# Layer norm sums gathered on VectorE ahead of TensorE's ones matmuls

## What was changed

VectorE adds the four blocks of z of each of slabs 0 to 2 into one (`tmp` rows 1, 2, 9), and their four squares into one (rows 10, 11, 12), by a reduction over a transposed view. The ones matmuls over these six rows, and over the four blocks and squares of slab 3, all come after the last chunk. ScalarE's squares of a slab now wait for the gather of the slab before.

```diff
--- before.py
+++ after.py
@@ -67,7 +67,7 @@
         18: (70, (26,)), 19: (None, (27,)), 20: (71, (28,)), 21: (None, (29, 30)), 22: (None, (31,)), 23: (None, ())}
 
 CENTRE = (range(1, KB), tuple(k for k in range(1, KB) if k not in (2, 5, 8, 11, 14)))
-SUMS = {(2, 0): 0, (2, 3): 1, (3, 2): 2}
+ZG, SG = (1, 2, 9), (10, 11, 12)
 
 
 def slot_of(n):
@@ -122,7 +122,7 @@
     p_new = put("p_new", [128, 2, 128], f32, xr + 2 * NPG * 512)
     v_ring_x = put("v_ring_x", [128, VR - VP, 512], f32, xr + 2 * NPG * 512 + 1024)
     x_b = put("x_b", [128, KB, T], f32, xr)
-    ln_b = put("ln_b", [128, 9, NY], f32, xr)
+    ln_b = put("ln_b", [128, 13, NY], f32, xr)
     raw = put("raw", [128, RING, CK * CW])
     w_hi = put("w_hi", [128, RING, CK * CW], f32r)
     w_lo = put("w_lo", [128, RING, CK * CW], f32r)
@@ -180,7 +180,7 @@
     o_sb = put("o_sb", [128, 2, 512], f32, r5)
     o_new = put("o_new", [128, 2, 512], f32, r5 + 4096)
     o_mix = put("o_mix", [128, 2, 128], f32, r5 + 8192)
-    ln_a = put("ln_a", [128, 9, NQ], f32, r5)
+    ln_a = put("ln_a", [128, 13, NQ], f32, r5)
     q_t = put("q_t", [128, NH, T])
     rq = region(4 * DB * NH * 16)
     q_pad = put("q_pad", [128, DB, NH, 16], f32, rq)
@@ -265,6 +265,7 @@
         sa_t, sa_hi, sa_lo = sem("sa_t"), sem("sa_hi"), sem("sa_lo")
         shift_mm, shift_kept, shifted, prepared = sem("shift_mm"), sem("shift_kept"), sem("shifted"), sem("prepared")
         squared, part_mm, part_a, part_b, total_mm = sem("squared"), sem("part_mm"), sem("part_a"), sem("part_b"), sem("total_mm")
+        z_gathered, sq_gathered = sem("z_gathered"), sem("sq_gathered")
         mean_kept, var_done, sd_done, rstd_kept, rstd_mm = (
             sem("mean_kept"), sem("var_done"), sem("sd_done"), sem("rstd_kept"), sem("rstd_mm"))
         centred, scaled, normed, x1_hi, x1_lo = (
@@ -922,21 +923,22 @@
                 pe.wait_ge(g_free, 4 * (last_slab + 1))
                 pe.matmul(A[:, 0, 0:z.shape[2]], ones[:], z[:, 0, :], start=True, stop=True).then_inc(shift_mm, 1)
 
-            def sums(z, tmp, g, slab, round_):
+            def sums(z, tmp, slab, round_):
 
                 n = z.shape[2]
-                if g == 0:
-                    pe.wait_ge(shifted, 4 * round_ + 4)
-                    if round_:
-                        pe.wait_ge(total_mm, 2)
+                pe.wait_ge(z_gathered, 3 * (round_ + 1))
+                for g in range(3):
+                    pe.matmul(A[32 * g:32 * g + 32, 1, 0:n], ones[:, 0:32], tmp[:, ZG[g], :], start=True, stop=False)
+                pe.wait_ge(sq_gathered, 3 * (round_ + 1))
+                for g in range(3):
+                    pe.matmul(A[32 * g:32 * g + 32, 2, 0:n], ones[:, 0:32], tmp[:, SG[g], :], start=True, stop=False)
                 for q in range(4):
-                    if g:
-                        pe.wait_ge(g_free, 4 * (slab + g) + q + 1)
-                    mm = pe.matmul(A[32 * q:32 * q + 32, 1, 0:n], ones[:, 0:32], z[:, 4 * g + q, :], start=g == 0, stop=g == 3)
+                    pe.wait_ge(g_free, 4 * (slab + 3) + q + 1)
+                    mm = pe.matmul(A[32 * q:32 * q + 32, 1, 0:n], ones[:, 0:32], z[:, 12 + q, :], start=q == 3, stop=True)
                 mm.then_inc(part_mm, 1)
                 for q in range(4):
-                    pe.wait_ge(squared, KB * round_ + 4 * g + q + 1)
-                    mm = pe.matmul(A[32 * q:32 * q + 32, 2, 0:n], ones[:, 0:32], tmp[:, 5 + q, :], start=g == 0, stop=g == 3)
+                    pe.wait_ge(squared, KB * round_ + 12 + q + 1)
+                    mm = pe.matmul(A[32 * q:32 * q + 32, 2, 0:n], ones[:, 0:32], tmp[:, 5 + q, :], start=q == 3, stop=True)
                 mm.then_inc(part_mm, 1)
 
             def warm(count):
@@ -967,9 +969,7 @@
                     chunk(AO + 4 * s + c, SL_A + s, CK * c, 0, 7, mix_parts, NQ)
                     if s == 1 and c == 1:
                         shift_sum(z1q, SL_A, 0)
-                    if (s, c) in SUMS:
-                        sums(z1q, ln_a, SUMS[s, c], SL_A, 0)
-            sums(z1q, ln_a, 3, SL_A, 0)
+            sums(z1q, ln_a, SL_A, 0)
             totals(ln_a, NQ, 0)
             warm(6)
 
@@ -995,13 +995,7 @@
                     chunk(DN0 + DNC * s + c, SL_DN + s, CK * c, 0, FB - 1, h_parts, NY)
                     if s == 1 and c == 2:
                         shift_sum(z2, SL_DN, 1)
-                    if s == 1 and c == 16:
-                        sums(z2, ln_b, 0, SL_DN, 1)
-                    if s == 2 and c == 8:
-                        sums(z2, ln_b, 1, SL_DN, 1)
-                    if s == 3 and c == 8:
-                        sums(z2, ln_b, 2, SL_DN, 1)
-            sums(z2, ln_b, 3, SL_DN, 1)
+            sums(z2, ln_b, SL_DN, 1)
             totals(ln_b, NY, 1)
 
 
@@ -1335,7 +1329,7 @@
 
             def squares(z, tmp, g, slab, round_):
                 if g:
-                    act.wait_ge(part_mm, 8 * round_ + 2 * g)
+                    act.wait_ge(sq_gathered, 3 * round_ + g)
                 for q in range(4):
                     if g == 0:
                         act.wait_ge(shifted, 4 * round_ + q + 1)
@@ -1347,7 +1341,7 @@
 
                 n = tmp.shape[2]
                 par = (ln1_sb, ln2_sb)[round_]
-                act.wait_ge(part_mm, 8 * round_ + 7)
+                act.wait_ge(part_mm, 2 * round_ + 1)
                 act.activation(tmp[:, 3], A[:, 1, 0:n], ACT.Copy).then_inc(part_a, 1)
                 act.wait_ge(var_done, round_ + 1)
                 act.activation(ln_s[:, 3:6], ln_s[:, 0:3], ACT.Sqrt, bias=tiny[:, 15:16]).then_inc(sd_done, 1)
@@ -1837,7 +1831,7 @@
 
             def norm(z, tmp, blocks, round_, split):
                 n = tmp.shape[2]
-                dve.wait_ge(part_mm, 8 * round_ + 8)
+                dve.wait_ge(part_mm, 2 * round_ + 2)
                 dve.tensor_copy(tmp[:, 4], A[:, 2, 0:n]).then_inc(part_b, 1)
                 dve.wait_ge(total_mm, 2 * round_ + 1)
                 then(dve.tensor_scalar(ln_s[:, 0:3], A[:, 0, 0:3], 1.0 / (32 * D), None, ALU.mult))
@@ -1868,6 +1862,17 @@
                         scale(k + ahead)
                     if k >= 3 and k % 2:
                         lo(UP0 + k // 2 + 1)
+
+            def gather(z, tmp, g, slab, round_):
+                if g == 0:
+                    dve.wait_ge(shifted, 4 * round_ + 4)
+                else:
+                    dve.wait_ge(g_free, 4 * (slab + g + 1))
+                dve.tensor_reduce(tmp[:, ZG[g]], z[:, 4 * g:4 * g + 4].rearrange("p k t -> p t k"), AX.X,
+                                  ALU.add).then_inc(z_gathered, 1)
+                dve.wait_ge(squared, KB * round_ + 4 * g + 4)
+                dve.tensor_reduce(tmp[:, SG[g]], tmp[:, 5:9].rearrange("p k t -> p t k"), AX.X,
+                                  ALU.add).then_inc(sq_gathered, 1)
 
             def unshift_partial(k):
                 dve.wait_ge(shift_kept, 1)
@@ -1896,15 +1901,20 @@
                 if f == AO + 8:
                     for k in range(8, 12):
                         add_x(k)
+                    gather(z1q, ln_a, 0, SL_A, 0)
                 if f == AO + 9:
                     for k in range(8, 12):
                         unshift_partial(k)
                 if f == AO + 10:
                     for k in range(12, 16):
                         add_x(k)
+                if f == AO + 11:
+                    gather(z1q, ln_a, 1, SL_A, 0)
                 if f == AO + 12:
                     for k in range(12, 16):
                         unshift_partial(k)
+                if f == AO + 14:
+                    gather(z1q, ln_a, 2, SL_A, 0)
                 if f % 4 == 1:
                     s = (f - AO) // 4
                     for j in range(4):
@@ -1967,6 +1977,8 @@
                     c = n - DN0 - DNC
                     if c == 7:
                         unshift(z2, ln_b, 1)
+                    if c in (16, DNC + 8, 2 * DNC + 8):
+                        gather(z2, ln_b, c // DNC, SL_DN, 1)
                     if c in (9, 11, 13):
                         for k in range(4 + 2 * (c - 9), 8 + 2 * (c - 9)):
                             residual_shift(k)
```

## What the kernel has to compute

```python
def layer_norm(x, g, b):
    xf = x.astype(jnp.float32)
    mu = jnp.mean(xf, axis=-1, keepdims=True)
    var = jnp.mean(jnp.square(xf - mu), axis=-1, keepdims=True)
    y = (xf - mu) * lax.rsqrt(var + LN_EPS) * g.astype(jnp.float32) + b.astype(jnp.float32)
    return y.astype(x.dtype)

def trunk_layer(...):
...
    mix = jnp.einsum('bqm,md->bqd', jnp.concatenate([a, m], axis=-1), w_out)
    x = layer_norm(DEEPNORM_ALPHA * x + mix, ln1_g, ln1_b)
    f, conv_state = conv_ffn(x, conv_prefix, w_up, conv_w, conv_b, w_down)
    x = layer_norm(DEEPNORM_ALPHA * x + f, ln2_g, ln2_b)
...
```

## Where the time went without the edit

| | before |
|---|---|
| time, median of 3 runs (lowest to highest) | 1332.17 us (1331.63 to 1332.93) |
| span of the profiled execution, the only time its profile has | 1329.8 us |
| PE busy | 1302.4 us, 98% |
| DVE busy | 768.1 us, 58% |
| ACT busy | 598.2 us, 45% |
| mean granted TensorE clock | 0.996 of full speed |
| PE in the chain that ended last | 91% |

### Profiler output for the unedited kernel

How to read it: one execution, slowest core, us unless ns; L and a number is a source line. 1 busy time by engine, 2 the same in 40 slices (tenths; PEclk the granted TensorE clock), 3 DMA queues, 4 the chain that set the end, 5 groups by cost and what they waited for, 6 DMA issues and landing times.

```text
span 1329.8 us, 25440 instructions
## 1 busy us (share of the span) xinstructions
PE 1302.4 (98%) x9748; PEld 1210.7 (91%) x9748; DVE 768.1 (58%) x1263; ACT 598.2 (45%) x966; POOL 167.7 (13%) x281
## 2 busy tenths in 40 slices
PE   9999999999999999999999999999999999999995
PEld 8988677776679899999999999999999999999995
DVE  5658877774446685565566556556556445443434
ACT  4443322343334584555455465455455333333434
POOL 4510000023210220010001001001000500000002
PEclk9999999999999999999999999999999999999998
DMA  8868999989976365555555555555555655555552
GB/s 283 231 217 294 303 378 359 282 282 360 356 283 205 95 191 174 169 152 174 170 154 175 164 159 165 169 167 153 174 172 150 199 169 159 159 165 158 169 159 72
DMA packets 98987, 271.50 MB, mean 204 GB/s; under 512 B 13129, under 2 KB 21394, under 8 KB 98738
## 3 DMA queue, kind: packets, MB, share of 16 engines
q1 hardware_dynamic: 82978, 221.86, 53.8%
q10 hardware_dynamic: 8464, 28.88, 6.5%
q0 software_dynamic: 7424, 19.15, 4.1%
HBM read 264.66 MB, written 5.18 MB: 203 GB/s over the span
## 4 chain that ended last, share of the span: by engine, by line
PE 91%; DVE 3%; DMA 2%; SPq 1%; issue 1%; ACT 1%; ACTq 0%; DVEq 0%
PE G L485 28%; PE G L486 27%; PE G L487 27%; PE A L838 2%; DMA k_ring<-in_kT_cache 2%; PE A L653 1%; PE A L753 1%; SPq L313 1%; DVE w_lo L1450 1%; PE A L669 0%; PE A L935 0%; DVE z L1858 0%; DMA raw<-in_w_iq 0%; PE A L766 0%; SPq L292 0%
## 5 line engine op out<-in xcount | busy, mean ns | idle before, releaser
L1450 DVE TENSOR_TENSOR w_lo<-raw,w_hi 128x1024 fp32r<-128x1024 f32 x353 | 433.7, 1229 | 405.0 <-ACT w_hi L1097 403.9
L1097 ACT ACTIVATE w_hi<-raw 128x1024 fp32r<-128x1024 f32 x353 | 372.8, 1056 | 504.8 <-PE G L487 456.8
L485 PE MATMUL G<-x_hi,w_hi 128*128 128x290 f32 (+1 forms) x1856 | 556.7, 300 | 4.0 <-DVE w_lo L1450 1.8
L486 PE MATMUL G<-x_lo,w_hi 128*128 128x290 f32 (+1 forms) x1856 | 551.3, 297 | 0.0
L487 PE MATMUL G<-x_hi,w_lo 128*128 128x290 f32 (+1 forms) x1856 | 548.2, 295 | 0.0
L485 PEld LDWEIGHTS G<-x_hi,w_hi 128*128 128x128 f32 x1856 | 348.3, 188 | 12.4 <-issue 11.1
L486 PEld LDWEIGHTS G<-x_lo,w_hi 128*128 128x128 f32 x1856 | 350.1, 189 | 0.2
L487 PEld LDWEIGHTS G<-x_hi,w_lo 128*128 128x128 f32 x1856 | 348.1, 188 | 0.0
L485 PE MATMUL G<-h_hi,w_hi 128*128 128x288 f32 x704 | 208.9, 297 | 0.0
L486 PE MATMUL G<-h_lo,w_hi 128*128 128x288 f32 x704 | 207.7, 295 | 0.0
L487 PE MATMUL G<-h_hi,w_lo 128*128 128x288 f32 x704 | 207.1, 294 | 0.0
(11 more groups left out here) (312 smaller groups left out, 1137.6 us busy)
## 6 DMA issues: line engine op xcount, KB each, us to landing
raw<-in_w_up SPq DMA_DIRECT2D x176, 512.0 KB, 3.6
raw<-in_w_down SPq DMA_DIRECT2D x88, 512.0 KB, 3.6
k_ring<-in_kT_cache SPq DMA_DIRECT2D x128, 256.0 KB, 4.8
raw<-in_w_in ACTq DMA_DIRECT2D x48, 512.0 KB, 5.3
raw<-in_w_out SPq DMA_DIRECT2D x32, 512.0 KB, 5.8
v_ring_x<-in_v_cache SPq DMA_DIRECT2D x32, 256.0 KB, 5.3
v_ring_x<-in_v_cache POOLq DMA_DIRECT2D x28, 256.0 KB, 5.9
v_ring_p<-in_v_cache SPq DMA_DIRECT2D x20, 256.0 KB, 5.1
```

What stands on the lines that cost most here:

```text
L485: pe.matmul(out, hi, xh, start=start, stop=False)
L486: pe.matmul(out, hi, xl, start=False, stop=False)
L1097: act.activation(w_hi[:, c, 0:width], raw[:, c, 0:width], ACT.Copy).then_inc(hi_done, 1)
L1450: dve.tensor_tensor(w_lo[:, c, 0:width], raw[:, c, 0:width], w_hi[:, c, 0:width].bitcast(f32), ALU.subtract).then_inc(lo_done, 1)
```

## A guess before measuring

TensorE, busy 98% of the span, was taken as the bound. Second norm -3.6 us, first norm 0, later sums at the two ends +0.6 (0.3 each): about -3.0 us, giving 1329.2 us, range 1326.8 to 1331.4.

## Timing with the edit

The edit hardly moved the run time (+0.28%).

The changed kernel took 1335.94 us (median of 10 runs, 1334.14 to 1337.17) against 1332.28 us for the kernel before beside it (10 runs, 1330.36 to 1334.42): ratio 1.0028, 95% interval 1.002 to 1.0036. It is slower by 3.7 us, where 3 us faster was forecast.

What follows compares the result with a forecast made beforehand.

Steps and rivals of the forecast that it cites:

- A block of sums costs TensorE 1.2 us, and six go: Both norms, mid-slab: each block of sums delays the next weight matmul 1.20 us; three per norm go, 7.2 us in all.
- The second norm doesn't feel the gathers: Second norm: pairs of reductions lie many chunks from an eviction, so TensorE doesn't feel them and 3.6 us are gained.
- A reduction of 4 x 290 elements takes 1.35 us: VectorE, both norms: twelve added reductions, estimated at 1.35 us each, 2.7 a pair, from a 1.23 us subtraction of 1024.
- With the second pair ahead of the eviction, slab 3's first tile comes 0.6 us later than before: First norm: second pair, queued before slab 2's eviction, ends at 438.4; slab 3's first tile comes at 438.9, 0.6 us later.
- The third block's 1.2 us comes back, the third pair pushes the end to about where it was, and this norm gains nothing: First norm, slab 3 and end: 1.2 us returns, but the third pair delays the last split and eviction; gain nothing.
- Were the reductions 2.7 us each, the time would be near 1337 us: Strongest way to slower (slower: chance 0.05): reductions reading across blocks take 2.7 us each, first norm loses about 8 us.

## Looking back

### Why the prediction was wrong

The cause of the slower time is the first norm. VectorE's reductions across four blocks took 2.2 to 2.3 us each, where 1.35 had been assumed, and with two pairs of them in its queue VectorE reached the eviction of slab 2 so late that TensorE stood still for 5.88 us. The matmuls behind the wait then ran at half the clock for 3 us, and the third pair held up the end. The first norm lost 6.5 us, where 0.3 had been forecast. The second gained 3.5 us, where 3.3 had been forecast.

Runs of changed kernels show the cause. With two plain additions in place of each reduction, in the same places, the second pair took 2.53 us instead of 4.05, TensorE's wait fell to 2.47 us, and the kernel took 1328.55 us, against 1331.41 before. With the same reductions, but the second pair queued behind that eviction, the wait fell to 1.80 us and the kernel took 1330.46. In both of them, in the changed kernel and in one with reductions of 1.36 us for the squares, the wait is the time of all gathers queued ahead of the eviction, less 2.5 to 2.6 us: 5.88 us of wait for 8.41 us of gathers in the changed kernel, 4.14 for 6.73 with the faster squares, 2.47 for 5.07 with the additions, and 1.80 for 4.40 with one pair behind the eviction.

Point by point:

- *A block of sums costs TensorE 1.2 us, and six go.* Right. With the change in the second norm alone the kernel took 1327.95 us, 3.5 us under the one before; three blocks less a slightly longer end had been put at 3.3. In the first norm the blocks went too, but what they freed was lost in the wait, the lower clock and the end.
- *The second norm doesn't feel the gathers.* Right. There VectorE is idle for 1.97 us in most chunks of the kernel before, and no eviction is near; reductions of 2.3 us cost TensorE nothing.
- *A reduction of 4 x 290 elements takes 1.35 us.* This is the step that failed. It was sized by a subtraction of 1024 neighbouring elements. In a run where the squares' reductions took neighbouring elements they did take 1.36 us; with addends 1160 bytes apart it took 2.2 to 2.3 us, 1.6 to 1.7 times as much.
- *With the second pair ahead of the eviction, slab 3's first tile comes 0.6 us later than before.* The mechanism was right, and its size was wrong by that term: it came 3.4 us later, and the eviction 4.7, measured from the norm's first sum. With the short additions, whose pairs of 2.5 us are near the 2.7 assumed, slab 3 started as early as before (23.90 us after the first sum, 23.86 before).
- *The third block's 1.2 us comes back, the third pair pushes the end to about where it was, and this norm gains nothing.* Two sizes were wrong here. The lower clock behind the long wait, which the prediction didn't have, took 1.4 us, about as much as the third block gave back. The end, for which the prediction allowed 0.9 us (0.6 by the third pair, 0.3 by the six narrow matmuls), grew by 3.1 us: in order stand the third pair, the last weight split and the last eviction. With the short additions it grew by 1.3 us (1.80 to 3.06), their wait of 2.47 us was followed by the lower clock as well, and the first norm lost 1.5 us, so these terms were somewhat too small even for short gathers.
- *Were the reductions 2.7 us each, the time would be near 1337 us.* This way to the other side, with slower reading across blocks, is nearly what happened; it was given too little weight.

The kernel before already had rows that told it. Two small reductions in it add four elements that lie 128 bytes apart (line, engine, op, tiles, count, then busy us, mean ns of one, idle before):

```profile
L1779 DVE TENSOR_REDUCE pick<-ident 128x16 f32<-128x64 f32 x2 | 0.5, 268 | 0.1
...
L1498 DVE TENSOR_REDUCE msum<-ident 128x32 fp32r<-128x128 f32 x1 | 0.4, 376 | 0.0
```

From 64 to 128 elements the time goes from 268 to 376 ns, 1.69 ns an element. Carried on to 1160 elements, as an estimate from only two rows, that makes 268 + 1096 x 1.69 = 2120 ns, close to the 2.2 to 2.3 us measured. The subtraction of 1024 elements, at 1.23 us, was the wrong row to size by.

The Trainium skill, page "Advanced Engine Details and Errata", section "SBUF Cachelines", says that SBUF has lines of 16 bytes and that an access pattern which enters another line with each element pays for it. The runs agree as far as they go: 1.36 us at a distance of 4 bytes, 2.2 to 2.3 at 1152 or 1160; none tried a distance near 16 bytes. The Trainium skill, page "VectorE: DVE Perf Modes", section "Rules for kernel authors", tells the reader to expect rate 1x of `tensor_reduce` on a hot path and calls it the slowest operation of the engine. By the rows it keeps the pace of the subtraction (1160 elements in 1.36 us, 1024 in 1.23) only with neighbouring elements.

### What to carry to other kernels

Size a new instruction by a row of the same operation with the same distance between elements, not by one of the same length; here four blocks were added faster by two plain additions (about 1.25 us) than by a reduction across them (2.2 to 2.3 us). An engine that is 58% busy over the span can be full in one stretch: add up all that is put ahead of an instruction for which the bounding engine waits, as beyond the idle time left there each further microsecond was one of waiting. A change that acts in two places is judged place by place: here one gained 3.5 us and the other lost 6.5.

### What the runs showed of the hardware

A reduction over 1160 elements took 1.36 us where the four addends of a sum lie side by side and 2.2 to 2.3 us where they lie 1152 or 1160 bytes apart, in one and the same kernel.

A gap in TensorE's matmuls can be paid twice. Behind gaps of 6.2 us between matmul starts (reductions across blocks, as changed), 4.4 us (squares' reductions over neighbouring elements) and 2.8 us (additions for the reductions), the matmuls ran for about 3 to 4.7 us at a granted clock of 0.50; behind 2.1 us (second pair queued behind the eviction) they ran at 1.00. Four gaps don't say what decides it. With the additions the first two matmuls behind the gap still had the full clock, and the dip came after them.
